# Gate and up projections of a transformer kernel as Strassen products of halves, in three segments

**Profiler page.** The page is one execution under the profiler, slowest core; times in us unless marked ns, Lnnn a source line. Parts: engine busy times, 40 slices in busy tenths (PEclk is TensorE's granted clock), DMA queues, the critical chain, the costliest instruction groups (busy, mean ns, idle before and its releaser), DMA issues.

```text
span 2758.4 us, 37206 instructions
## 1 busy us (share of the span) xinstructions
PE 2702.3 (98%) x13426; PEld 2227.3 (81%) x13426; DVE 1018.9 (37%) x1857; ACT 1093.4 (40%) x1754; POOL 1273.4 (46%) x713
## 2 busy tenths in 40 slices
PE   9999999999999999999999999999999999999997
PEld 7777888888877888888878788888887888888886
DVE  6674322115453222105555225221147643422212
ACT  7664323225564332223255234322237443433221
POOL 3654444444454444444445534444444463444442
PEclk9999999999999999999999999999999999999998
DMA  4301232233302222332313312232322341232231
GB/s 180 115 2 47 97 101 91 99 107 100 103 24 74 98 91 99 102 105 79 107 45 123 116 56 82 91 102 97 106 84 95 104 153 46 69 107 91 99 106 61
DMA packets 69220, 252.06 MB, mean 91 GB/s; under 512 B 7680, under 2 KB 7936, under 8 KB 68864
## 3 DMA queue, kind: packets, MB, share of 16 engines
q1 hardware_dynamic: 68112, 247.43, 26.6%
q10 hardware_dynamic: 1008, 3.28, 0.4%
HBM read 248.58 MB, written 2.10 MB: 91 GB/s over the span
## 4 chain that ended last, share of the span: by engine, by line
PE 89%; DVE 6%; ACT 3%; issue 1%; DMA 0%; POOL 0%; DVEq 0%; SPq 0%; POOLq 0%; ACTq 0%
PE ps L628 25%; PE ps L629 25%; PE ps L630 25%; PE ps L795 3%; PE ps L833 2%; PE ps L818 2%; PE ps L737 1%; PE ps L739 1%; PE ps L738 1%; ACT pr L1229 1%; DVE ps L2017 1%; DVE x L2021 1%; DVE xl L1668 1%; PE ps L1040 1%; PE ps L1041 1%
## 5 line engine op out<-in xcount | busy, mean ns | idle before, releaser
L540 POOL TENSOR_TENSOR w_lo<-w_raw,w_hi 128x1024 fp32r<-128x1024 f32 x460 | 1109.8, 2417 | 1297.2 <-ACT w_hi L1160 1294.5
L628 PE MATMUL ps<-xh,w_hi 128*128 128x512 f32 x2260 | 885.9, 392 | 10.9 <-POOL w_lo L540 4.8
L630 PE MATMUL ps<-xh,w_lo 128*128 128x512 f32 x2260 | 880.6, 390 | 0.0
L629 PE MATMUL ps<-xl,w_hi 128*128 128x512 f32 x2260 | 880.4, 390 | 0.0
L1160 ACT ACTIVATE w_hi<-w_raw 128x1024 fp32r<-128x1024 f32 x462 | 485.0, 1055 | 529.3 <-PE ps L630 475.0
L628 PEld LDWEIGHTS ps<-xh,w_hi 128*128 128x128 f32 x2260 | 425.0, 188 | 107.1 <-issue 11.9
L630 PEld LDWEIGHTS ps<-xh,w_lo 128*128 128x128 f32 x2260 | 424.8, 188 | 88.9
L629 PEld LDWEIGHTS ps<-xl,w_hi 128*128 128x128 f32 x2260 | 425.0, 188 | 87.7 <-issue 1.0
L629 PE MATMUL ps<-hl,w_hi 128*128 128x512 f32 x704 | 273.9, 389 | 0.0
L628 PE MATMUL ps<-hh,w_hi 128*128 128x512 f32 x704 | 273.9, 389 | 0.0
L630 PE MATMUL ps<-hh,w_lo 128*128 128x512 f32 x704 | 273.9, 389 | 0.0
(11 more groups left out here) (299 smaller groups left out, 2971.7 us busy)
## 6 DMA issues: line engine op xcount, KB each, us to landing
w_raw<-weights_in SPq DMA_DIRECT2D x462, 512.0 KB, 3.2
x<-x_in SPq DMA_DIRECT2D x4, 512.0 KB, 7.5
mem<-mem_in ACTq DMA_DIRECT2D x2, 1024.0 KB, 4.8
x_out<-x SPq DMA_DIRECT2D x4, 512.0 KB, 2.6
rope<-rope_in SPq DMA_DIRECT2D x1, 512.0 KB, 10.4
tab<-tables_in ACTq DMA_DIRECT2D x2, 256.0 KB, 2.7
tab<-tables_in SPq DMA_DIRECT2D x1, 384.0 KB, 10.7
small<-small_in ACTq DMA_DIRECT2D x1, 326.5 KB, 4.6
```

The source lines that it names most:

```text
L540: nc.gpsimd.tensor_tensor(w_lo[:, slot], w_raw[:, slot], w_hi.bitcast(f32)[:, slot], ALU.subtract).then_inc(lo_ready, 1)
L628: nc.tensor.matmul(dst, w_hi[:, slot, w], hi, start=first, stop=False)
L629: nc.tensor.matmul(dst, w_hi[:, slot, w], lo, start=False, stop=False)
L630: return nc.tensor.matmul(dst, w_lo[:, slot, w], hi, start=False, stop=last)
```

**Old kernel.**

| what | before |
|---|---|
| time, median of 3 runs | 2760.85 us (2757.74 to 2761.82) |
| span of the profiled execution, first to last instruction | 2758.4 us |
| TensorE matmul busy | 2702.3 us, 98% |
| VectorE busy | 1018.9 us, 37% |
| ScalarE busy | 1093.4 us, 40% |
| GpSimd busy | 1273.4 us, 46% |
| DMA, mean | 91 GB/s |
| mean granted TensorE clock | 0.994 of full speed |
| 280 to 517 us, gate and up of the first layer: TensorE, VectorE, ScalarE, GpSimd busy | 237.00, 66.07, 75.30, 104.03 us of 237.00 |

**Task.**

```
gate, up = jnp.split(h @ w_gate_up[layer], 2, axis=-1)
x = x + (jax.nn.silu(gate) * up) @ w_down[layer]
...
def swiglu(h, w_gu, w_down):
    g, u = jnp.split(h @ w_gu, 2, axis=-1)
    return (jax.nn.silu(g) * u) @ w_down
```

**Change tried.** The 22 pairs of gate and up tiles of a feed-forward part are cut into segments of 8, 8 and 6 hidden tiles. Each segment is followed by its own part of the down projection, over 8, 8 or 6 hidden tiles, and the three parts are added up in x or y_dn. The first two pairs stay as they were. Each of the other 20 pairs (80 in the kernel) is seen as a 2x2 block product: gate and up by the two halves of the input features, times the two halves of the features by the two halves of the tokens. It takes seven block products of 4 input tiles by 256 tokens, in place of eight. For these, VectorE and ScalarE form four combinations of the input blocks with their high and low parts once for each feed-forward part (t_f, t_hi, t_lo), and VectorE forms four combinations of the weight blocks for each pair (w_sum). ScalarE copies three of the partial results out of PSUM (ev) and VectorE adds them. GpSimd makes six of the seven low parts of the weights, VectorE the other one. The order of the weights in DRAM follows, made on the host.

```diff
-DN_CHUNKS = 3
+CLASSIC = 2
+SEGMENTS = {"a": 8, "b": 8, "c": 6}
+QUADS = 7
...
+def feed_forward_parts(f):
+    parts = [(f"gu{f}", 2 * CLASSIC)]
+    for part, n in SEGMENTS.items():
+        parts += [(f"pairs{f}{part}", 2 * (n - (CLASSIC if part == "a" else 0))), (f"dn{f}{part}", KT)]
+    return parts
...
-        hh = place("hh", [P, FJ, T], 0, f32r)
-        hl = place("hl", [P, FJ, T], 44, f32r)
+        hh = place("hh", [P, KT, T], 0, f32r)
+        hl = place("hl", [P, KT, T], 16, f32r)
+        y_dn = place("y_dn", [P, KT, T], 32)
+        x_f = place("x_f", [P, 2, T // 2], 32)
+        t_f = place("t_f", [P, 2, 4, T // 2], 36)
+        ev = place("ev", [P, 3, T // 2], 48)
+        t_hi = place("t_hi", [P, 4, 4, T // 2], 64, f32r)
+        t_lo = place("t_lo", [P, 4, 4, T // 2], 80, f32r)
+        w_sum = place("w_sum", [P, 4, T], 96)
...
+        HALF = T // 2
+        EV_FIRST = 8
+        SUM_OF = {2: 0, 3: 1, 4: 2, 5: 3}
+        def quad(w, name, q):
+            first = (q % 2) * T
+            return w[:, (CHUNK0[name] + q // 2) % RING, first:first + T]
+        def raw(name, pair, gate, half):
+            first = half * T
+            return w_raw[:, (CHUNK0[name] + 2 * pair + gate) % RING, first:first + T]
+        def pair_banks(name, pair):
+            if pair % 2 == 0:
+                return 4, 5, 6
+            r = BANK0[name] % RING
+            return tuple((r + 1 + i) % RING for i in range(3))
+        def each_pair(engine, name, body):
+            n = PAIRS[name]
+            body(0, None)
+            with engine.Fori(1, n // 2) as i:
+                body(1, i)
+                body(2, i)
+            body(n - 1, None)
+        def pair_at(value, i, per):
+            return value if i is None else i * (2 * per) + (value - 2 * per)
...
+            def quad_lows(name):
+                def body(pair, i):
+                    for q in range(QUADS):
+                        if q == 5:
+                            continue
+                        pool.wait_ge(hi_ready, pair_at(product_done(name, pair, q), i, QUADS))
+                        src = w_sum[:, SUM_OF[q]] if q in SUM_OF else raw(name, pair, q == 6, q != 0)
+                        last = nc.gpsimd.tensor_tensor(quad(w_lo, name, q), src, quad(w_hi, name, q).bitcast(f32),
+                                                       ALU.subtract)
+                        if q == 6:
+                            last.then_inc(lo_ready, 2)
+                        else:
+                            last.then_inc(quad_lo, 1)
+                each_pair(pool, name, body)
+            def feed_forward_lows(f):
+                for part in SEGMENTS:
+                    quad_lows(f"pairs{f}{part}")
+                    c0 = CHUNK0[f"dn{f}{part}"]
+                    lows(c0, c0 + (LEAD if part == "c" else KT))
...
+            def quarter(q, k):
+                if q in (0, 1, 5):
+                    at = (slice(None), k + (0 if q == 0 else 4), slice(HALF if q == 5 else 0, T if q == 5 else HALF))
+                    return xh[at], xl[at]
+                kind = {2: 1, 3: 0, 4: 2, 6: 3}[q]
+                return t_hi[:, kind, k], t_lo[:, kind, k]
+            def pair_products(name, combined=None):
+                def body(pair, i):
+                    banks = dict(zip("abc", pair_banks(name, pair)))
+                    g = PAIR0[name] + pair
+                    def product_of(q, bank, begins, hook=None):
+                        for k in range(4):
+                            if hook is not None:
+                                hook(k)
+                            hi, lo = quarter(q, k)
+                            w = slice(k * P, (k + 1) * P)
+                            dst = ps[:, banks[bank], 0:HALF]
+                            nc.tensor.matmul(dst, quad(w_hi, name, q)[:, w], hi, start=begins and k == 0, stop=False,
+                                             skip_group_check=True)
+                            nc.tensor.matmul(dst, quad(w_hi, name, q)[:, w], lo, start=False, stop=False,
+                                             skip_group_check=True)
+                            last = nc.tensor.matmul(dst, quad(w_lo, name, q)[:, w], hi, start=False, stop=k == 3,
+                                                    skip_group_check=True)
+                        last.then_inc(chunk_done, 1)
+                    def low_ready(q):
+                        n = 5 * g + q + 1
+                        pe.wait_ge(quad_lo, pair_at(n, i, 5))
+                    def added(n):
+                        pe.wait_ge(ev_added, pair_at(n + EV_FIRST, i, 4))
+                    low_ready(0)
+                    added(4 * (g - 2) + 4)
+                    if pair == 1:
+                        pe.wait_ge(evac_done, BANK0[name])
+                    product_of(0, "a", True)
+                    low_ready(1)
+                    added(4 * (g - 2) + 1)
+                    product_of(1, "b", True)
+                    low_ready(2)
+                    pe.wait_ge(ev_copied, pair_at(3 * g + 1, i, 3))
+                    product_of(2, "a", False, combined if pair == 0 else None)
+                    low_ready(3)
+                    added(4 * (g - 2) + 3)
+                    product_of(3, "c", True)
+                    low_ready(4)
+                    pe.wait_ge(ev_copied, pair_at(3 * g + 2, i, 3))
+                    product_of(4, "a", False)
+                    pe.wait_ge(quad_lo_sum, pair_at(g + 1, i, 1))
+                    pe.wait_ge(ev_copied, pair_at(3 * g + 3, i, 3))
+                    product_of(5, "c", False)
+                    pe.wait_ge(lo_ready, pair_at(CHUNK0[name] + 2 * pair + 2, i, 2))
+                    added(4 * g + 2)
+                    product_of(6, "a", False)
+                each_pair(pe, name, body)
+            def segments(f):
+                def combined(k):
+                    pe.wait_ge(tl_ready, 4 * f + k + 1)
+                for part, n in SEGMENTS.items():
+                    pair_products(f"pairs{f}{part}", combined if part == "a" else None)
+                    hl_s.n += n
+                    def hidden_ready(k):
+                        pe.wait_ge(hl_ready, hl_s.n - n + k + 1)
+                    linear(f"dn{f}{part}", n, lambda m, k: (hh[:, k, :], hl[:, k, :]), ready=hidden_ready)
             def feed_forward(f):
                 linear(f"gu{f}", KT, x_tiles, ready=x_tile_ready, after_first=sum_squares)
-                hl_s.n += FJ
-                def hidden_ready(k):
-                    pe.wait_ge(hl_ready, hl_s.n - FJ + k + 1)
-                linear(f"dn{f}", FJ, lambda m, k: (hh[:, k, :], hl[:, k, :]), ready=hidden_ready)
+                segments(f)
...
+            def high_quad(name, pair, q, i=None):
+                g, c = PAIR0[name] + pair, CHUNK0[name] + 2 * pair
+                if q in (0, 6):
+                    raw_in(c + (q == 6), i)
+                if q in SUM_OF:
+                    n = 4 * g + {3: 1, 4: 2, 2: 3, 5: 4}[q]
+                    act.wait_ge(sums_ready, pair_at(n, i, 4))
+                src = w_sum[:, SUM_OF[q]] if q in SUM_OF else raw(name, pair, q == 6, q != 0)
+                free = product_done(name, pair - 1, q) if pair else quad_free(name, q)
+                act.wait_ge(chunk_done, pair_at(free, i, QUADS))
+                A(quad(w_hi, name, q), src, ACT.Copy).then_inc(hi_ready, 1)
...
+            def pairs(f, part):
+                name, after = f"pairs{f}{part}", CHUNK0[f"dn{f}{part}"]
+                n, j0 = PAIRS[name], CLASSIC if part == "a" else 0
+                done0 = n_.prod.n
+                def copy_part(pair, i, which, q, bank):
+                    g = PAIR0[name] + pair
+                    act.wait_ge(chunk_done, pair_at(product_done(name, pair, q), i, QUADS))
+                    used = 4 * (g - 1) + (1, 3, 2)[which]
+                    act.wait_ge(ev_added, pair_at(used + EV_FIRST, i, 4))
+                    A(ev[:, which], ps[:, pair_banks(name, pair)["abc".index(bank)], 0:HALF],
+                      ACT.Copy).then_inc(ev_copied, 1)
+                def silu(pair, i):
+                    g = PAIR0[name] + pair
+                    act.wait_ge(ev_added, pair_at(4 * g + 4 + EV_FIRST, i, 4))
+                    A(tmpa[:, pair % 2], tmpa[:, pair % 2], ACT.Silu).then_inc(silu_ready, 1)
+                def hidden_high(pair, i):
+                    act.wait_ge(prod_ready, pair_at(done0 + pair + 1, i, 1))
+                    j = j0 + pair
                     dst = hh[:, j, :] if i is None else \
-                        hh[:, bass.ds(i * 2 + j, 1), :].rearrange("p a t -> p (a t)")
-                    A(dst, tmpb[:, j % 2], ACT.Copy).then_inc(hh_ready, 1)
+                        hh[:, bass.ds(i * 2 + (j - 2), 1), :].rearrange("p a t -> p (a t)")
+                    A(dst, tmpb[:, pair % 2], ACT.Copy).then_inc(hh_ready, 1)
+                def body(pair, i):
+                    last = pair == n - 1
```

(211 more changed lines are left out.)

205 lines of the change are left out of this document (132 added, 73 removed).

**Forecast.** TensorE was taken to bound the feed-forward parts; the 64 us saved on matmuls went to a 0.8 us stall in every pair, and 12 us of delays at starts and segment ends made 2773 us, range 2702 to 2830.

**Effect.** The edit cost 6.7% of the run time.

| | before | after |
|---|---|---|
| time, median | 2760.18 us (2757.74 to 2761.82, 4 runs) | 2943.46 us (2939.47 to 2946.58, 4 runs) |
| ratio, 95% interval | | 1.0665 (1.065 to 1.0679) |
| span of the profiled execution | 2758.4 us | 2937.7 us |
| mean granted TensorE clock | 0.994 | 0.972 |
| time in the span at the lower clock | 32.2 us | 166.7 us |

A forecast was written before the change was run, and what follows sets the result against it.

The forecast's parts named there:

- The side: Whole kernel: slower by about 12 us; chance 0.48 slower by over 0.2%, 0.43 faster, 0.09 within 0.2%.
- The matmuls: Gate and up pairs on TensorE: 84 matmuls of 0.120 us, 10.08 us for 10.88; 64 us saved over 80 pairs.
- The chain of VectorE's and ScalarE's work that ends in ScalarE's copy for the sixth product: In each changed pair: VectorE's operations, then ScalarE's hidden high part and bank copy, hold up the sixth product.
- Its length: From the end of one pair: 6.8 us and 1.2 us, 8.0 us against five products of 7.2 us; stall 0.8 us.
- The price of a collision: VectorE operations on two SBUF operands take 1049 or 1068 ns for 692 beside GpSimd; about 70% of them hit.
- near 10 us: VectorE's work in a changed pair: 7.5 us alone, near 10 us with GpSimd's collisions.
- 10.9 us a pair, nothing gained: Changed pairs: a stall of 0.8 us in every pair makes 10.9 us, so nothing is gained over the 80.
- 12 us for all that comes at the start of a feed-forward part and at the ends of the segments: Combining inputs delays first tiles and short segments wait for their last hidden tile: 3 us per feed-forward part, 12 us in all.
- The wait for the last hidden tile of a segment: At the ends of short segments: a wait counted within the 3 us for each feed-forward part.
- The other side, 2709 us: GpSimd and VectorE collide in under a third of operations, chain under 7.2 us, only 12 of 64 us lost; faster 0.43.

**Why the prediction had the side right and the size wrong.**

The main cause of the loss is that GpSimd and VectorE hold each other up. GpSimd's low parts of the weights and VectorE's new operations on two SBUF operands (weight sums, low parts, products, scalings) fall on each other; a sum of 128x512 took 0.68 us alone and 1.8 us beside GpSimd. VectorE's operations add up to 11.1 us in a pair of gate and up tiles where they come to 7.6 us without the collisions, and TensorE waits for what VectorE and ScalarE hand over: a pair took 12.63 us, where it takes 10.08 us when nothing waits. With GpSimd's low parts cut to 16 columns, the kernel went from 2943.5 to 2766.8 us and the pairs of later segments to 10.08 us. With GpSimd at full width and three of VectorE's four weight sums left out, it went to 2785.4 us. So the loss takes both, VectorE's added work and its collisions with GpSimd.

The Trainium skill, page "SBUF — State Buffer", section "Who interferes with whom", states that a VectorE instruction with two SBUF inputs contends with a GpSimd instruction that reads SBUF, that the port pair which they share is an exclusive lock, and that a VectorE instruction with at most one SBUF input, outside the modes that use both port pairs, is not touched. The traces agree: 0.68 against 1.8 us for two SBUF operands, 1.1 us more, which is most of one GpSimd operation (1.26 us at the least), and 409 to 426 ns in all 80 cases for the addition of 128x256 with one operand in PSUM. The same section says that transfers and compute engines do not slow each other; the sums at 0.68 us beside 114 GB/s agree.

Point by point:

- The side: the sum came out 12 us slower than before, with a chance of 0.48 for slower and 0.43 for faster, so the right side was close to a coin toss. The measured 2943.5 us lie far outside the range (2702 to 2830 us).
- The matmuls: 0.120 us each, 10.08 us a pair where nothing waits, and so up to 64 us less over 80 pairs. Right, to the hundredth. Half of it was seen with GpSimd narrow (pairs 34.8 us shorter in all), most of it with the combinations of the input blocks left out as well (51.9 us).
- The chain of VectorE's and ScalarE's work that ends in ScalarE's copy for the sixth product: right in kind. 67 pairs stopped there, for 120.1 us.
- Its length: this is the step that failed. The prediction let the chain begin with the pair and last 8.0 us, 6.8 of VectorE and 1.2 of ScalarE, so that TensorE would stall for 0.8 us behind its five products of 7.2 us. In the 56 pairs that are neither the first nor the last of a segment, VectorE began it 1.05 us into the pair, as it was still busy with the additions and scalings of the pair before; the prediction put this at nothing. Then VectorE's part took 7.2 us and ScalarE's 1.1 us. Together this makes a stall of 2.2 us on average (1.5 to 2.5 us), not 0.8 us. The collisions are in both terms: with GpSimd narrow the chain began 0.54 us into the pair, VectorE's part took 5.0 us, and nothing stalled.
- The price of a collision: 1.05 us for 0.69 us, from rows that were means over hit and free operations. A full hit cost 1.1 us more and not 0.36 us. The two sums of raw weights were hit in nearly every pair (1.66 and 1.68 us on average), the other operations of the chain less often or in part (0.73 to 1.17 us). Over the six operations of the chain the two errors nearly cancel, by luck (7.2 us against 6.8). Over a whole pair VectorE's work was 11.1 us, not near 10 us.
- "10.9 us a pair, nothing gained": 12.63 us. This term alone is 140 us of the 179 us between the spans. A part of it is the clock, which the prediction left out: in a pair of 14.08 us the sixth and seventh products took 2.39 and 2.08 us of matmuls where 1.44 us each is usual. The lower of the two levels (1.2 GHz) was granted for 166.7 us of the span against 32.2 us before, in short stretches; 25 of the 28 that began in a pair began 9.3 to 11.2 us into it, during the wait ahead of the sixth product or just behind it. When the waits went, most of these stretches did too (87.8 us with GpSimd narrow, 47.2 us without the combinations as well). Within the pairs TensorE worked for 101 us at the lower level; half of that, some 50 us, is an estimate of what the clock cost them. The cost of the clock apart from the waits was not tried.
- 12 us for all that comes at the start of a feed-forward part and at the ends of the segments: too small. With GpSimd narrow it was about 72 us: 29 us in the first changed pairs of the feed-forward parts, 35 us in the other work and 8 us in down. Leaving out the combinations as well was worth 45 us (2766.8 to 2722.1 us), with the halved clock behind their waits. The wait for the last hidden tile of a segment, which the prediction had named, was there and small: 4.9 us in all four parts.
- The other side, 2709 us if VectorE and GpSimd hardly met: with them kept apart the kernel took 2766.8 us. Even that was not faster than before (1.0025 of it), because of the combinations.

With ScalarE's copy for the sixth product moved ahead in its order, the kernel took 2930.5 us, only 13 us less: the pairs gave back 35 us and down lost 23 us, as VectorE then was busy for 11.4 us of a pair of 12.4 us. The order was not what cost most of the time. Which exact split of 1.8 us falls to waiting on either engine stays open, since GpSimd's spans are rough.

**What to carry to other kernels.**

When arithmetic is traded for helper work, price each helper operation in the company that it will have: list those of VectorE with two SBUF operands, and where GpSimd works more than half of the time, reckon with up to one GpSimd operation on top of each. Not every one is hit: here nine such operations a pair, one of them of half width, took 3.5 us more in all, with GpSimd at work for 8.8 us of 12.9 us. Look at the spread of a row (least, median, most), not at its mean, as a mean over hit and free operations hides the price. Ask also when a chain can begin: here VectorE was 1.05 us behind when the pair began. And price the work that comes once for each stage, since it stands in front of an engine that was never waiting: here 45 us of a gain of 64 us.

**What the runs showed of the hardware.**

- VectorE's operation of 128x512 on two SBUF operands: 677 to 683 ns with GpSimd nearly idle, 1780 ns in the median beside it, up to 2525 ns. GpSimd's own subtraction of 128x512 took 1.26 us at the least and 1.82 us at the most.
- Another order made other operations collide: the scaling of the up tile (128x512) took 818 ns on average, and 1939 ns once one copy of ScalarE's stood two places earlier, with nothing else changed.
- Matmuls of 256 columns keep 0.120 us apart in groups of 12 with two or three waits between the groups, as long as these are met already: a boundary cost nothing that can be seen in the 10.08 us of a pair.
- With waits of 1.3 to 2.4 us ahead of the sixth product in each of the 56 pairs that are neither the first nor the last of a segment, the clock fell to its lower level in about every third pair, mostly for 3.4 us at a time; with GpSimd narrow and these waits gone it did so only in the first changed pair of the last two feed-forward parts.
